# Reordering small work around the attention, the first expert and the kernel's start in a two-layer decoder trunk

### What is the reference?

```python
def mixer_sublayer(x, pos, w_in, g_q, w_uq, g_kv, w_ukv, w_o_mla, w_o_dsa, w_out):
    c_q, c_kv, k_r, dq, dk, dv, iq, ik, iw, gates = split_cols(x @ w_in)
    y_a = mla_branch(c_q, c_kv, k_r, pos, g_q, w_uq, g_kv, w_ukv) @ w_o_mla
    y_b = dsa_branch(dq, dk, dv, iq, ik, iw, pos) @ w_o_dsa
    g = jax.nn.sigmoid(gates.astype(jnp.float32)).astype(x.dtype)
    merged = g[..., :D_MODEL] * y_a + g[..., D_MODEL:] * y_b
    return merged @ w_out
...
    for e in range(N_EXPERTS):
        y = y + comb[:, e:e + 1] * swiglu(t, w1[e], w3[e], w2[e])
```

### Which lines change?

- Start: the turn of x's second half moves into the first product of the first tile, after two of its four blocks.
- Attention, VectorE: one split and two top-k rounds that came ahead of the first row maxima go between the maxima, as do the later rounds (steps 0 to 6 have one each); the selection comes at step 7, and the split of unit 22 at step 15.
- Attention, TensorE: the second gate piece of steps 8 and 9 goes to steps 16 and 17. The first branch's heads are turned at step 16, not 17, into banks 4 and 5 (the scores' banks) in place of 2 and 3, and the wait for all of the projection's evacuations comes only ahead of the second branch's turn. ScalarE's evacuations and unit heads follow this order.
- First expert: the router's weights and crowding flags come after the first group's hidden product and a split, not ahead of the fourth split. The head and the rest of x and the scaling of y are made in four quarters, in separate places.

```diff
+        def heads_bank(m, t):
+            return bank[(2 if m else 4) + t]
+        def piece_of_x(i):
+            return i // 2, slice(i % 2 * W, (i % 2 + 1) * W)
...
-                    if kind == "first" and (w, g, half) == ("w2", 2, 0):
+                    if kind == "first" and (w, half) == ("w2", 0) and 1 <= g <= 4:
+                        t, at = piece_of_x(g - 1)
                         act.wait_ge(rests_made, EARLY[0] + 1)
-                        act.copy(x_parts[HEAD][:, :, :], x[:, :, :]).then_inc(x_head_made, 1)
+                        act.copy(x_parts[HEAD][:, t, at], x[:, t, at]).then_inc(x_head_made, 1)
...
                 for i in range(16 + 1):
                     if i < 16:
                         exps(i)
+                    else:
+                        heads_turned(0)
                     if i >= 1:
                         turned_probs(i - 1)
...
-                    if i in (7, 8):
-                        chunk_tile(7, i - 7)
-                    if i == 9:
+                    if i in (7, 9):
+                        chunk_tile(7, (i - 7) // 2)
+                    if i == 10:
                         head(21)
-                    if i == 11:
+                    if i == 14:
                         head(22)
-                    if i in (13, 15):
-                        chunk_tile(8, (i - 13) // 2)
                     if i == 15:
-                        head(23)
...
-                heads_turned(0)
+                        chunk_tile(8, 0)
+                chunk_tile(8, 1)
+                head(23)
...
-            (the router's weights and crowding flags, here)
+            def weights_and_crowding():
+                (the same operations)
...
+                    if kind == "first" and (w, g, half) == ("w3", 0, 1):
+                        weights_and_crowding()
+                    if kind == "first" and (w, half) == ("w2", 1) and 1 <= g <= 4:
+                        t, at = piece_of_x(g - 1)
+                        dve.wait_ge(x_head_made, g)
+                        dve.tensor_tensor(x_parts[REST][:, t, at], x[:, t, at], x_parts[HEAD][:, t, at].bitcast(F32), ALU.subtract).then_inc(x_rest_made, 1)
+                    if kind == "first" and (w, half) == ("w3", 0) and g >= NG - 4:
+                        t, at = piece_of_x(g - (NG - 4))
+                        step(dve.tensor_scalar(y[:, t, at], x[:, t, at], ALPHA, None, ALU.mult))
...
-                rest(16)
-                best_keys(range(1, 3))
...
                 for u in range(16):
                     maxima(u)
-                    if u == 0:
-                        rest(17)
-                    if u < 5:
-                        best_keys(range(3 + u, 4 + u))
+                    if u < 2:
+                        rest(16 + u)
+                    if u < 7:
+                        best_keys(range(1 + u, 2 + u))
                     if u == 4:
                         rest(18)
-                    if u == 6:
+                    if u == 7:
                         selection()
                     if u == 7:
                         rest(19)
...
-                    if u == 13:
+                    if u == 15:
                         rest(22)
...
                 for i in blocks_:
                     if (l, c, half) == (0, 0, 0) and i % 2 == 0:
+                        if (i, t) == (2, 0):
+                            pe.wait_ge(x_in2, 16)
+                            for tile in range(T):
+                                turn_half(0, tile, 1)
                         pe.wait_ge(rests_made if i else first_rest, 1)
...
-                if 2 <= i < 10:
+                if 2 <= i < 8 or i in (16, 17):
                     gate_piece(f)
                     f += 1
                 if i >= 3:
                     pv(i - 3)
-                if i == 17:
-                    pe.wait_ge(proj_ev, base + T * NCH)
+                if i == 16:
+                    pe.wait_ge(row_max, 16 * (l + 1))
                     heads_turn(0)
...
+            pe.wait_ge(proj_ev, base + T * NCH)
             heads_turn(1)
...
-                    pe.wait_ge(x_rest_made, 1)
+                    pe.wait_ge(x_rest_made, 2 * T)
```

More of the change, by code:

```diff
@@ L901, in turned_probs, with heads_turned @@
                     act.copy(pT[:, u % NPT, :], bank[6 + u % 2][:, 0:384]).then_inc(p_ev, 1)
+                def heads_turned(m):
+                    for t in range(T):
+                        act.wait_ge(o_tr, 4 * l + 2 * m + t + 1)
+                        act.copy(oT[:, HEAD, m, :, t * P:(t + 1) * P], blocks(heads_bank(m, t), 4)).then_inc(oT_ev, 1)
                 for i in range(16 + 1):
@@ L1046, in dve_experts @@
             make_rest(dve, FIRST + SPLIT - 1)
[L1048 to L1063, removed]
@@ L1064, in dve_experts @@
-            step(dve.tensor_tensor(jobs[0:1, E:2 * E], s4[:, E:2 * E], over[:, E:2 * E], ALU.subtract))
-            step(dve.tensor_copy(jobs[0:1, 2 * E:2 * E + 1], s4[:, 2 * E - 1:2 * E]))
-            dve.sem_inc(routed, 1)
+            def weights_and_crowding():
+                E = EXPERTS
+                dve.wait_ge(pos_mm, 2)
+                over, s1, s2, s4 = (flags[0:1, i * 16:(i + 1) * 16] for i in range(4))
+                step(dve.tensor_scalar(over[:, E:2 * E], bank[4][0:1, 0:E], float(CAP), None, ALU.is_gt))
+                dve.wait_ge(exp_done, 1)
+                step(dve.tensor_tensor(r_exp, r_exp, r_sel, ALU.mult))
+                step(dve.reduce_sum(r_one[:, :, 1:2], r_exp, AX_X))
+                step(dve.reciprocal(r_one[:, :, 2:3], r_one[:, :, 1:2]))
+                dve.tensor_tensor(r_comb, r_exp, r_one[:, :, 2:3].to_broadcast([P, T, EXPERTS]), ALU.mult).then_inc(placed, 1)
+                dve.wait_ge(placed, 1)
+                dve.tensor_copy(cur[:, 2:4], r_comb[:, :, 0:1].rearrange("p t n -> p (t n)")).then_inc(comb_put, 1)
+                for src, dst, by in ((over, s1, 1), (s1, s2, 2), (s2, s4, 4)):
+                    step(dve.tensor_tensor(dst[:, E:2 * E], src[:, E:2 * E], src[:, E - by:2 * E - by], ALU.add))
+                step(dve.tensor_copy(jobs[0:1, 0:E], over[:, E:2 * E]))
+                step(dve.tensor_tensor(jobs[0:1, E:2 * E], s4[:, E:2 * E], over[:, E:2 * E], ALU.subtract))
+                step(dve.tensor_copy(jobs[0:1, 2 * E:2 * E + 1], s4[:, 2 * E - 1:2 * E]))
+                dve.sem_inc(routed, 1)
@@ L1128, in job @@
                         turned(g - 1)
-                    if kind == "first" and (w, g, half) == ("w2", 2, 1):
-                        dve.wait_ge(x_head_made, 1)
-                        dve.tensor_tensor(x_parts[REST][:, :, :], x[:, :, :], x_parts[HEAD][:, :, :].bitcast(F32), ALU.subtract).then_inc(x_rest_made, 1)
+                    if kind == "first" and (w, g, half) == ("w3", 0, 1):
[7 more added lines that the diff above has]
+                        step(dve.tensor_scalar(y[:, t, at], x[:, t, at], ALPHA, None, ALU.mult))
                     if kind in PAIR_GATHER and (w, g, half) == ("w3", NG - 1, 1):
@@ L1137, in job @@
                         pair_rest(3)
-                if kind == "first":
-                    for t in range(T):
-                        step(dve.tensor_scalar(y[:, t, :], x[:, t, :], ALPHA, None, ALU.mult))
                 if kind in OWN_SCATTER:
@@ L1461, in heads_rest @@
                         dve.wait_ge(oT_ev, 4 * l + 2 * m + t + 1)
-                        rest_of(dve, [oT[:, i, m, :, t * P:(t + 1) * P] for i in (HEAD, REST)], blocks(bank[2 + t], 4), o_rest)
+                        rest_of(dve, [oT[:, i, m, :, t * P:(t + 1) * P] for i in (HEAD, REST)], blocks(heads_bank(m, t), 4), o_rest)
                 def gate_mla(h):
@@ L1606, in pe_mixer @@
                     if (l, m) == (0, 0):
[L1607 to L1611, removed]
+                        if t == 0:
+                            keep_warm(pe, 0, 4)
+                            pe.wait_ge(x_in, 16)
+                            for tile in range(T):
+                                turn_half(0, tile, 0)
+                            keep_warm(pe, 0, 4)
                     if m == 0:
@@ L1732, in heads_turn @@
                     for k in range(4):
-                        ins = tp(bank[2 + t][:, k * P:(k + 1) * P], o_tok[m][t][:, k * P:(k + 1) * P])
+                        ins = tp(heads_bank(m, t)[:, k * P:(k + 1) * P], o_tok[m][t][:, k * P:(k + 1) * P])
                     ins.then_inc(o_tr, 1)
```

### Where does the old version spend its time?

One profiled execution on the slowest core, in us unless ns is written; L12 is line 12 of the kernel. 1 busy time (PEld: TensorE's weight loads), 2 busy tenths in 40 slices (PEclk: granted clock), 3 DMA queues, 4 the chain that ended last, 5 costly groups with the idle time before them and its releaser, 6 DMA issues.

```text
span 1624.1 us, 19196 instructions
## 1 busy us (share of the span) xinstructions
PE 1591.0 (98%) x7629; PEld 1322.8 (81%) x7630; DVE 1293.2 (80%) x1302; ACT 1024.6 (63%) x947; POOL 58.9 (4%) x54
## 2 busy tenths in 40 slices
PE   8999999999999999999999999999999999999996
PEld 7888788888788788878888888888888888888885
DVE  6794675445788468899889888889888889888887
ACT  5655544343465645776777776777776777776773
POOL 0000000000000002000000100000100000100000
PEclk9999999999999999999999999999999999999998
DMA  9543366556453355999999999999999999999992
GB/s 326 181 140 117 105 219 208 184 184 201 135 176 130 104 181 178 361 358 324 368 372 363 362 377 328 366 378 365 370 373 327 366 375 360 373 374 328 370 372 85
DMA packets 230687, 453.13 MB, mean 279 GB/s; under 512 B 9920, under 2 KB 15552, under 8 KB 230592
## 3 DMA queue, kind: packets, MB, share of 16 engines
q1 hardware_dynamic: 228400, 447.60, 78.1%
q10 hardware_dynamic: 2192, 4.23, 0.7%
HBM read 450.75 MB, written 1.05 MB: 278 GB/s over the span
## 4 chain that ended last, share of the span: by engine, by line
PE 90%; DVE 7%; ACT 2%; issue 1%; DMA 0%; DVEq 0%; ACTq 0%
PE bank L1528 27%; PE bank L1530 27%; PE bank L1529 27%; PE bank L2003 3%; DVE split L425 2%; PE bank L1698 1%; ACT split L419 1%; PE bank L1916 1%; DVE split L441 1%; PE bank L1889 0%; PE bank L1890 0%; PE bank L1727 0%; PE bank L1726 0%; ACT split L436 0%; DVE x L1241 0%
## 5 line engine op out<-in xcount | busy, mean ns | idle before, releaser
L441 DVE TENSOR_TENSOR split<-raw,split 128x2048 fp32r<-128x2048 f32 x327 | 747.7, 2289 | 103.1 <-ACT split L436 101.9
L436 ACT CAST split<-raw 128x2048 fp32r<-128x2048 f32 x327 | 625.5, 1914 | 185.5 <-PE bank L1530 185.5
L1528 PE MATMUL bank<-split,xe_pair 128*128 128x512 f32 x784 | 310.0, 395 | 0.5 <-DVE split L441 0.5
L1530 PE MATMUL bank<-split,xe_pair 128*128 128x512 f32 x784 | 305.9, 390 | 0.0
L1529 PE MATMUL bank<-split,xe_pair 128*128 128x512 f32 x784 | 305.3, 389 | 0.0
L425 DVE TENSOR_TENSOR split<-raw,split 128x2048 fp32r<-128x2048 f32 (+3 forms) x96 | 208.3, 2174 | 111.3 <-ACT split L419 110.9
L419 ACT CAST split<-raw 128x2048 fp32r<-128x2048 f32 (+3 forms) x96 | 174.4, 1817 | 168.6 <-PE bank L1530 168.3
L1528 PE MATMUL bank<-split,xT 128*128 128x512 f32 (+2 forms) x544 | 217.8, 400 | 4.3 <-DVE split L425 2.4
L1530 PE MATMUL bank<-split,xT 128*128 128x512 f32 (+2 forms) x544 | 208.7, 384 | 0.0
L1529 PE MATMUL bank<-split,xT 128*128 128x512 f32 (+2 forms) x544 | 208.7, 384 | 0.0
L1528 PE MATMUL bank<-split,hT 128*128 128x512 f32 x488 | 190.6, 391 | 0.0
(11 more groups left out here) (248 smaller groups left out, 1604.1 us busy)
## 6 DMA issues: line engine op xcount, KB each, us to landing
raw<-moe_w_dram SPq DMA_DIRECT2D x330, 1024.0 KB, 6.1
raw<-w_in_dram SPq DMA_DIRECT2D x31, 1024.0 KB, 5.1
raw<-dense_w_dram SPq DMA_DIRECT2D x30, 1024.0 KB, 5.1
raw<-w_out_dram SPq DMA_DIRECT2D x8, 1024.0 KB, 5.1
early<-moe_w_dram SPq DMA_DIRECT2D x6, 1024.0 KB, 14.0
raw<-w_o_mla_dram SPq DMA_DIRECT2D x4, 1024.0 KB, 5.1
raw<-w_o_dsa_dram SPq DMA_DIRECT2D x4, 1024.0 KB, 5.4
raw<-w_in_dram SPq DMA_DIRECT2D x4, 912.0 KB, 5.2
```

The source lines that it names most:

```text
L436: act.copy(split[:, n % SPLIT, HEAD, :], landing(n, j)[:, :]).then_inc(heads_made, 1)
L441: dve.tensor_tensor(split[:, n % SPLIT, REST, :], landing(n, j)[:, :], split[:, n % SPLIT, HEAD, :].bitcast(F32), ALU.subtract).then_inc(r ...
L1528: pe.matmul(out_, act_[REST], w[HEAD], start=first, stop=False)
L1530: return pe.matmul(out_, act_[HEAD], w[REST], start=False, stop=last)
```

### How long did it take before?

| | us |
|---|---|
| median of three | 1624.46 (1624.42 to 1627.68) |
| the profiled execution's own time | 1625.77 |
| its span | 1624.1 |
| TensorE matmul busy (PE) | 1591.0 (98%) |
| VectorE busy (DVE) | 1293.2 (80%) |
| ScalarE busy (ACT) | 1024.6 (63%) |
| GpSimd busy (POOL) | 58.9 (4%) |

### What was expected?

TensorE was taken as the bound, busy 1591.0 of 1624.1 us. Gains of 3.5 + 6 + 2 + 1 = 12.5 us, taken as 11.5, gave 1613.0 us, range 1608.5 to 1619.5.

### What happened to the run time?

Run time went down by 1.1%.

The changed kernel takes 1607.97 us (median of four, 1607.88 to 1609.51) against 1625.18 us before (now also the median of four, with 1625.89 added to the three ahead): ratio 0.9894, 95% interval 0.9877 to 0.9911. The profiled execution took 1608.03 us, with a span of 1606.3 us, 17.8 us under the span of before.

A forecast was written before the change was run, and what follows sets the result against it.

The forecast's parts named there:

- The danger named: Attention steps eight to ten, 1.25 us shorter each for TensorE, now wait for VectorE: 3 us per layer lost; slower 0.02.
- Start of an attention: Both layers: a cast and two top-k rounds move between the row maxima; about 3.5 of 3.8 us waiting back.
- End of an attention: Both layers: moved gate pieces and early heads' turn win 1.8 us idle and 1.3 us clock per layer, 6 us.
- Kernel start: Turning x's second half one piece earlier brings casts forward: about 1 us of 2.4 us waits for first splits.
- First expert: Quartering small steps hides three split waits of 2.8 us; the moved router chain may cost 0.6 again: 2 us.
- The allowance: Whole kernel: the 12.5 us sum was taken as 11.5, since some waits will reappear elsewhere.

### Why the kernel became faster, and by more than was predicted

**The main cause.** TensorE bounds this kernel, and the change let it stand still for less time at four kinds of places. With that a second loss went away, the half-speed clock that followed some of these waits. By the spans of the two profiled executions the gain is 17.8 us: 3.1 at the start, 6.1 and 6.0 in the two attentions, 2.4 in the first expert, 0.2 elsewhere. Of this the clock is about 4.7 us: when only the gaps of the kernel before were filled with small matmuls that nobody reads, and nothing was moved, most executions had a span of 1619.3 or 1619.4 us against 1624.1, and the median fell from 1625.70 to 1621.08 us. The other 13 us are work that no longer waits. The rows show 12.2 of them: 1.4 in the wait for the second unit's split at the start, 3.8 in the waits for the first row maxima, 3.7 in the gaps at the attentions' ends and 1.2 in the stretches ahead of them, and 2.1 in waits for splits in the first expert.

**What was right.** That TensorE is the bound, that its work doesn't change, that only its gaps and its clock can pay, and that all four places would give something. The danger named, that steps 8 to 10 of the attention would now wait for VectorE, did not come: TensorE has no gap in 100 to 200 us and in 500 to 600 us of the changed kernel.

**Start of an attention, predicted 3.5 us in both layers.** The direction and size hold. With VectorE's split and top-k rounds put back ahead of the first row maxima, the second layer took 2.1 us longer, with an unchanged clock; twice that is 4.2. The prediction took 3.5 of the 3.8 us of waiting and gave no reason for the rest; none of this wait remained.

**End of an attention, predicted 6 us in both layers.** Mis-sized by 2. The gain of 6.1 us in the first layer's mixer is 2.1 for the start of the attention, 1.6 of clock (with the gaps of the kernel before filled by small matmuls this stage took 207.3 us in place of 208.9) and so 2.4 at the end. The second layer's 6.0 divide in the same way, with 1.5 of clock. Both layers give 4.8 of waits and 3.1 of clock, 7.9 us. The predicted 1.8 us of idle per layer were the two visible gaps (0.86 and 0.97 us); the stretch ahead of them, where TensorE's short instructions follow each other more slowly than they could, shows no gap but gave another 0.6 us. It can be read directly: from the last head's scores to the branch projection TensorE took 8.99 us before and 9.04 us after (158.73 to 167.72 and 151.01 to 160.05), though the changed kernel does twelve gate matmuls more there, about 2.5 us; that is 2.4 us gained, 1.8 of it in the two gaps. The second layer has the same 8.99 and 9.04. The clock was taken at 1.3 us, discounted from the 1.6 to 1.8 that the windows showed, for no reason in the rows, and the sum of 3.1 us per layer was entered as 6, not 6.2.

The prediction gave the pieces the 1.8 us and left the early turn of the heads a mention. In fact neither does it alone: with the two gate pieces of the attention's last steps put back into its middle the kernel took 1613.43 us, with the heads turned one step later 1612.05, with both as changed 1607.97. Without the early turn a gap of 1.0 us ahead of each branch projection stays, and one of 0.5 us at the last probabilities; without the pieces gaps of 0.8 and 0.9 us stay.

**Kernel start, predicted 1 us.** Together with the end of the attentions this is the step that failed: it gave 3.1 us in the profiled executions. The wait for the second unit's split did shrink by 1.4 us, from 2.2 to 0.8. But the clock behind it was put at nothing in the sum, though the prediction counted it at the attention's end: before, the 4 us stretches from 16 and from 20 us have a granted clock of 0.79 and 0.78, which is 0.21 and 0.22 of 4 us, 1.7 us. After, both are 1.00.

```profile
16.00:20.00 4.00, 1.82 (x5) 1.44 (x5) 4.00 (x2) 3.49 (x2) 0.00 (x0) 0.79 1.11 288
20.00:24.00 4.00, 4.00 (x15) 3.20 (x14) 3.65 (x16) 0.00 (x0) 0.00 (x0) 0.78 1.05 388
```

```profile
16.00:20.00 4.00, 3.23 (x14) 2.74 (x15) 3.58 (x7) 2.65 (x2) 0.00 (x0) 1.00 1.12 285
20.00:24.00 4.00, 4.00 (x19) 3.30 (x18) 3.69 (x12) 1.45 (x1) 0.00 (x0) 1.00 1.06 394
```

With the start alone as before, the kernel took 1610.04 us, 2.1 us more by the medians, and in its profiled execution 3.1 us more. So the step was short by 1.1 us by the one measure and by 2.1 by the other. The levels are plain in the spacing of the same 512-column matmul, 0.43 us apart in the slow stretch and 0.23 us apart otherwise; they fit a clock at half and at full rate, 1.2 and 2.4 GHz. The Trainium skill, "TensorE: Matmul & The Clock Gate", Part 1, says that the clock has these two states and that activity of the engine brings the full one. The filled gaps agree, as small matmuls whose results nobody reads kept the clock at 1.00 through 160 to 200 and 560 to 600 us.

**First expert, predicted 2 us.** By the traces 2.4. Before, TensorE waited three times for a split unit: 1.2 us behind the router's small steps, 1.1 behind the rest of x and 0.5 behind the scaling of x. The last two are gone. The first moved with the router's steps, which VectorE now makes one group later, and is 0.7 us:

```profile
642.52 0.50 PE L1528 MATMUL bank<-split,xeT 128*128 128x512 f32 x1 [1.23 <-DVE split L441]
```

```profile
638.30 0.50 PE L1539 MATMUL bank<-split,xeT 128*128 128x512 f32 x1 [0.69 <-DVE split L445]
```

This wait stood 9.7 us into the first expert and now stands 20.7 us into it; the chain of work that ended last runs through the router's steps just ahead of it. So the forecast that moving them would cost about 0.6 us again came out, and the quarters of x and y cost TensorE nothing that shows. All this is read from the two traces: no run put the first expert's part back alone.

**The allowance.** The prediction took 1 us off its sum "since some waits will reappear elsewhere". None did, beside the 0.7 us that the expert's term had counted: from the first layer's first product with the hidden activations to the second layer's last indexer dot both kernels take 198.2 us, and after the second expert begins they differ by 0.2 us. By the spans the forecast fell short by 2.1 at the start, 2 at the attentions' ends, 0.7 at their starts, 0.4 in the expert and 1 of allowance, about 6 us in all; the median is 5.0 us under the forecast.

### What carries over to other kernels?

Where TensorE is the bound, price a wait as its length plus what the granted clock of the window behind it lost, at every place alike, and take no discount unless a row shows what would use it up. Keep a few pieces of independent matmul work for the end of a dependent chain, and also make the copies at its end early; here each measure alone left about 1.7 to 2.2 us per layer (3.8 where the clock fell), and only both closed the gap. Small idle matmuls are a cheap way to find out how much of a gap is clock, and even to get it back, once one of them has been timed.

### What did the runs show of the hardware that was not expected?

- The same wait lowers the clock in one place and not in another. With the gate pieces put back, gaps of 0.8 and 0.9 us in the first layer were followed by a window of 0.91, the same gaps in the second by 1.00. The wait of 1.9 us for the row maxima left the clock at 1.00 in both layers of the kernel before, lowered it in the first layer when everything else was as changed, and in the second when the gaps at the start and at the attentions' ends were filled and this one was not. So a gap puts 1.6 to 1.8 us at risk; whether it is paid isn't told by the gap's length. It differs between executions too: those of the kernel before have spans from 1622.4 us, with a mean granted clock of 0.995, to 1629.4 us, with 0.991. So one trace shows what one execution lost.
- Undoing one part at a time gives 5.8, 3.8, 6.0 and 3.1 us of span, 18.7 in all, without the first expert's part, where the whole is 17.8. The lower clock came back with three of the four parts, once (behind the row maxima) at a place where the kernel before had the full clock, so such differences don't add up.
- One small float32 matmul (128x128) took 0.22 us and counts as two records: 16 of them took 3.73 us and 9 took 2.17, with 32 and 18 records.
- In the profiled execution with fitted small matmuls, the records give a clock of 1.00 from 8 to 12 us, yet the matmuls start 0.43 us apart until 13.2 us:

```profile
8.00:12.00 4.00, 3.37 (x10) 2.52 (x10) 2.78 (x3) 1.22 (x2) 0.00 (x0) 1.00 1.05 392
```

```profile
9.76 0.63 PE L1529 MATMUL bank<-split,xT 128*128 128x512 f32 x1
10.18 0.63 PE L1530 MATMUL bank<-split,xT 128*128 128x512 f32 x1
...
13.54 0.40 PE L1529 MATMUL bank<-split,xT 128*128 128x512 f32 x1
13.77 0.39 PE L1530 MATMUL bank<-split,xT 128*128 128x512 f32 x1
```

  This execution was 1.7 us over the 1619.4 of most others. The Trainium skill, "TensorE: Matmul & The Clock Gate", under "Seeing it yourself", warns that the clock's records in a trace have been seen to be unreliable. These rows agree, so at a kernel's start the spacing of equal matmuls is the better witness.
